# A hybrid encoder layer: the inverse's first X by VectorE's 32x32 turns instead of TensorE products and ScalarE copies

### What is the reference?

```python
def wkv_step(S, inp):
    r_t, w_t, k_t, v_t, a_t, b_t = inp
    sa = jnp.einsum('bhij,bhj->bhi', S, a_t)
    S = S * w_t[:, :, None, :] + sa[..., None] * b_t[:, :, None, :] + v_t[..., None] * k_t[:, :, None, :]
    return S, jnp.einsum('bhij,bhj->bhi', S, r_t)
...
S_fin, y = lax.scan(wkv_step, wkv0.astype(f32), (tm(rh), tm(wh), tm(kh), tm(vh), tm(-kk), tm(kk * ah)))
```

### What does the change do?

XT's transpose X is written by VectorE's 32x32 transpose, straight from SBUF to SBUF, one instruction for each half of the heads (128x256, in squares of 32x32 that are each turned in place). XT at this point has entries only on the diagonal and within pairs of neighbouring tokens, so no entry lies outside the 32x32 squares of the diagonal. The TensorE products, the two PSUM fills and ScalarE's two copies go; a semaphore of its own (`x0_ok`) tells TensorE that X is there.

```diff
-            ("x0'", 0), ("x1'", 2), ("pt1", 6), ("pm1", 4)]
+            ("pt1", 6), ("pm1", 4)]
...
-            def invert_start(j):
-                for g in range(2):
-                    pe.wait_ge(xt0_ok.sem, xt0_ok.n(j, g))
-                    pe.wait_ge(f.read_of(f"x{g}'"), f.before(f"x{g}'", j - 1))
-                    for n, h in heads(g):
-                        mm = square(f"x{g}'", n, h, XT, lambda t, h: id2[t], 0, 0)
-                    mm.then_inc(full(f"x{g}'"), 1)
...
             def level_p(j, l):
                 for g in range(2):
                     if l == 1:
-                        pe.wait_ge(f.read_of(f"x{g}'"), f.nth(f"x{g}'", j - 1))
+                        pe.wait_ge(x0_ok.sem, x0_ok.n(j, g))
...
                 if not last:
-                    invert_start(j + 1)
                     turn_probs(j, 1)
...
-            def inverse_x(j):
-                for g in range(2):
-                    act.wait_ge(f.full_of(f"x{g}'"), f.nth(f"x{g}'", j - 1))
-                    act.activation(X[:, group[g]], h4(out(f"x{g}'")[:, 0:256]), ACT.Copy).then_inc(read(f"x{g}'"), 1)
...
                 if not last:
-                    inverse_x(j + 1)
                     probs_turned(j, 1)
...
+            def inverse_x(j):
+                for g in range(2):
+                    dve.wait_ge(xt0_ok.sem, xt0_ok.n(j, g))
+                    dve.transpose(X[:, group[g]], XT[:, group[g]]).then_inc(x0_ok.sem, 1)
...
                 if j + 2 <= LAST:
                     prep_z(j + 2)
+                if not last:
+                    inverse_x(j + 1)
                 states(j, 1, Ha)
                 normalise(j, 1)
```

More of the change, by code:

```diff
@@ L684, in tile_heads @@
     ez.per, ke_ok.per = 3, 2
-    one_ok, xt0_ok, diag_ok = sem("one_ok", 2), sem("xt0_ok", 2), sem("diag_ok")
+    one_ok, xt0_ok, x0_ok, diag_ok = sem("one_ok", 2), sem("xt0_ok", 2), sem("x0_ok", 2), sem("diag_ok")
     yq_ok, yrs, yg_ok, yb_ok = (sem(n) for n in "yq_ok yrs yg_ok yb_ok".split())
@@ L1057, in _ @@
             pe.wait_ge(setup.st_c.sem, setup.st_c.n(0))
-            invert_start(0)
             pe.wait_ge(setup.weighted.sem, setup.weighted.n(0))
@@ L1336, in _ @@
             sig_log(1)
-            inverse_x(0)
             for j in range(NT):
@@ L1572, in _ @@
             setup.sinks(dve)
+            inverse_x(0)
             dve.wait_ge(setup.zeroed.sem, setup.zeroed.n(1))
```

### Where does the old version spend its time?

How to read it: one execution, slowest core, us unless ns; L and a number is a source line. 1 busy time by engine, 2 the same in 40 slices (tenths; PEclk the granted TensorE clock), 3 DMA queues, 4 the chain that set the end, 5 groups by cost and what they waited for, 6 DMA issues and landing times. The chain is left out here.

```text
span 1555.5 us, 37588 instructions
## 1 busy us (share of the span) xinstructions
PE 1476.7 (95%) x15784; PEld 1408.8 (91%) x15784; DVE 722.2 (46%) x1216; ACT 589.2 (38%) x1231; POOL 150.6 (10%) x177
## 2 busy tenths in 40 slices
PE   6999999589999989989999999999999999999998
PEld 5999999577777777779999999999999999999998
DVE  6123333566666666543453444434443334444344
ACT  7442211256666666543342222332222332223321
POOL 3000000222333232132100000000000000000000
PEclk8999999799999999999999999999999999999999
DMA  7111110100000000321021110101111111101003
GB/s 191 36 49 41 45 49 13 35 3 4 4 3 4 4 17 18 85 74 65 18 83 54 55 54 27 54 27 54 54 34 47 33 48 54 54 27 54 27 0 116
DMA packets 82203, 66.67 MB, mean 43 GB/s; under 512 B 14625, under 2 KB 74187, under 8 KB 82091
## 3 DMA queue, kind: packets, MB, share of 16 engines
q1 hardware_dynamic: 80187, 64.44, 14.0%
q10 hardware_dynamic: 1840, 0.53, 0.2%
q0 software_dynamic: 64, 0.03, 0.0%
HBM read 59.60 MB, written 5.44 MB: 42 GB/s over the span
## 5 line engine op out<-in xcount | busy, mean ns | idle before, releaser
L106 PE MATMUL bank<-upper,w_first 128*128 128x384 f32 (+1 forms) x840 | 276.2, 329 | 4.3 <-DVE a_low L2052 2.9
L108 PE MATMUL bank<-upper,w_first 128*128 128x384 f32 (+1 forms) x840 | 274.5, 327 | 0.0
L2247 DVE TENSOR_TENSOR hT<-hT,bank 128x384 f32<-128x384 f32 (+1 forms) x384 | 198.4, 530 | 122.3 <-PE bank L108 119.8
L106 PE MATMUL bank<-u_hi,dw_hi 128*128 128x384 f32 (+1 forms) x768 | 250.7, 326 | 0.0
L108 PE MATMUL bank<-u_hi,dw_lo 128*128 128x384 f32 (+1 forms) x768 | 250.4, 326 | 0.0
L107 PE MATMUL bank<-u_lo,dw_hi 128*128 128x384 f32 (+1 forms) x768 | 250.3, 326 | 0.0
L2240 DVE TENSOR_TENSOR u_lo<-xn,u_hi 128x320 fp32r<-128x320 f32 (+1 forms) x96 | 51.5, 537 | 294.2 <-ACT u_hi L2202 294.2
L106 PEld LDWEIGHTS bank<-upper,w_first 128*128 128x128 f32 x840 | 158.2, 188 | 5.7 <-DVE a_low L2052 3.2
L106 PE MATMUL bank<-x_hi,w_hi 128*128 128x384 f32 (+1 forms) x480 | 160.4, 334 | 0.3 <-DVE x_lo L336 0.3
L107 PE MATMUL bank<-x_lo,w_hi 128*128 128x384 f32 (+1 forms) x480 | 158.6, 330 | 0.0
L108 PE MATMUL bank<-x_hi,w_lo 128*128 128x384 f32 (+1 forms) x480 | 158.5, 330 | 0.0
(11 more groups left out here) (294 smaller groups left out, 2566.2 us busy)
## 6 DMA issues: line engine op xcount, KB each, us to landing
w_stage<-in_w_up SPq DMA_DIRECT2D x32, 512.0 KB, 4.5
proj<-in_w_down SPq DMA_DIRECT2D x32, 512.0 KB, 4.0
proj<-in_x SPq DMA_DIRECT2D x18, 512.0 KB, 5.4
w_stage<-in_w_in SPq DMA_DIRECT2D x16, 512.0 KB, 3.8
w_stage<-in_w_in SPq DMA_DIRECT2D x8, 256.0 KB, 4.1
out_y_prompt<-w_stage SPq DMA_DIRECT2D x4, 512.0 KB, 2.6
w_stage<-in_w_out SPq DMA_DIRECT2D x6, 256.0 KB, 3.2
w_stage<-in_w_out SPq DMA_DIRECT2D x12, 128.0 KB, 3.4
```

The lines of the kernel that those rows point to most:

```text
L106: pe.matmul(out, hi, x_hi, start=first, stop=False)
L108: return pe.matmul(out, lo, x_hi, start=False, stop=last)
L2247: dve.tensor_tensor(hT[:, m, c:c + n], hT[:, m, c:c + n], bank[dn_bank(b, j)][:, 0:n], ALU.add).then_inc(dn_add.sem, 1)
```

### How long did it take before?

| | before |
|---|---|
| median of 3 runs | 1555.69 us |
| lowest and highest | 1551.27 and 1557.95 us |
| span of the profiled execution | 1555.5 us |
| PE busy | 1476.7 us, 95% |
| DVE busy | 722.2 us, 46% |
| ACT busy | 589.2 us, 38% |
| POOL busy | 150.6 us, 10% |
| mean granted TensorE clock | 0.987 |

### What was predicted before the run?

TensorE's matrix products were taken to fill the kernel. A loss of 0.4 to 2.4 us over eight boundaries and 0.5 to 2 us back at the first start summed to about zero: 1556 us, range 1550 to 1562.

### What happened to the run time?

The edit hardly moved the run time (+0.18%).

| | before | after |
|---|---|---|
| median | 1554.62 us (20 runs) | 1557.53 us (20 runs) |
| lowest and highest | 1551.27 and 1561.45 us | 1552.91 and 1563.78 us |
| span of the profiled execution | 1555.5 us | 1554.6 us |
| PE busy | 1476.7 us | 1470.5 us |
| DVE busy | 722.2 us | 727.4 us |

The ratio of after to before is 1.0018, with a 95% interval of 1.001 to 1.0026: a loss of 2.8 us, within half a per cent. The two profiled spans stand the other way round by 0.9 us; single executions of one kernel lie up to 11 us apart, so the ratio of many runs decides on the loss, and the traces are read for where work stands.

What follows compares the result with a forecast made beforehand.

Steps and rivals of the forecast that it cites:

- Of what is taken away only the 0.61 us: Step boundary: removing products and ScalarE copies saves only the first inverse product's 0.61 us wait for X; TensorE waits for Pr anyway.
- The turns: Step boundary: two VectorE transposes ahead of normalising Pr delay Pr and the inverse by their length, 0.66 to 0.9 us.
- The feared slower case: VectorE's transposes four times slower than a copy: 2.6 us a pair, 16 us over eight boundaries, kernel near 1572 us.
- The sum at a boundary: VectorE's added transposes against the saved 0.61 us: a loss of 0.05 to 0.3 us at each of eight boundaries.
- The first start: Inverse start ahead of the first step: longest wait, 2.5 us, and VectorE has less to do; 0.5 to 2 us back.

Runs made afterwards that it cites:

- a small fill: Changed kernel with transposes moved behind the normalising of Pr and two wide unread products ahead of the turn of the probabilities: 1547.54 us against 1556.16 us, ratio 0.995.

### Why was the prediction right, and what it left out?

**The time: right.** 1556 us were predicted, within 1550 to 1562, with no change to speak of as the likeliest case; 1557.5 us were measured, 0.18% slower (interval 0.1 to 0.26%). That the number lies so close is in part luck: the loss comes from a cost that the prediction put at nothing, and this cost happens to be small beside the range.

**The main cause of the 2.8 us lost is TensorE's clock, not the time that VectorE's new work takes on the path.** A step boundary is the stretch from the last state product of one step to the first inverse product of the next. The identity products that were taken from TensorE had stood in the time in which it waits there for VectorE's normalised probabilities. Without them TensorE was idle for 2.2 us at each boundary, and at some boundaries (three of eight in the profiled execution, none before) the granted clock fell from 2.4 to 1.2 GHz, just as the next step's chain of small products began or shortly before it. The proof is a kernel with the change and with the old products put back into TensorE's queue, their results read by nobody: it took 1554.4 us where the kernel before took 1558.0 us on the same chip, a ratio of 0.9977 (0.9961 to 0.9993) in place of 1.0018 (1.001 to 1.0026), at the same length of the boundary. Three wide products with a constant, also unread, gave 0.9975. The mean granted clock over the timed executions was 0.990 for the kernel before and with either fill, and 0.984 to 0.985 with the change alone. From 1.0018 to 0.9977 or 0.9975 is 6.4 or 6.7 us of 1556, about 4 to 9 us by the intervals.

The Trainium skill, "TensorE: Matmul & The Clock Gate", Part 1: The HAM clock gate, says that the throttled clock is the default and that activity releases it, and that the clock of this gate takes one of two levels. This case's traces agree: apart from the moments of change, the stretches read here are at 1.00 or 0.50, and the half stretches at the boundaries stand at idle times of TensorE of 2.2 and 2.8 us.

**"Of what is taken away only the 0.61 us" that the inverse waited for its X "is on the path": this step failed.** It was right for the chain of waits; the products were never what the next instruction waited for. It was wrong to conclude that taking them away is free. They kept TensorE at its full clock, and one fall of the clock cost 1.53 us in the step behind it (19.9 us from a fixed point at the boundary to the last level of the inverse, against 18.35 us in steps without a fall).

**The turns were placed on the path rightly, and sized rightly.** They were put at 0.33 to 0.45 us each; a pair holds VectorE for 0.69 us, so 0.34 us each, as fast as a copy of the same shape (0.33 us). The Trainium skill, "Vector Engine (DVE) Microarchitecture Reference", section 3.8, says of the transpose that it sustains one element per cycle per lane; that a turn costs what a copy costs agrees with it. The feared slower case, a turn four times as long as a copy and 1572 us, is out by the same row. What was not seen is what their place does to TensorE. In the kernel before 1.6 us lay between the last product on the state and the turn of the probabilities, and the identity products filled most of it. The turns, which hold the probabilities back, make it 2.2 us, all of it idle. With the turns moved behind the normalising the idle time was 1.6 us at seven boundaries (2.6 us at the last), and the clock fell at none of them in the profiled execution. So the missing products and the place of the turns share in the clock's loss.

**The sum at a boundary: small as expected, but of the other sign.** A loss of 0.05 to 0.3 us was expected; a boundary is 4.07 us long in place of 4.14 us, a gain of about 0.07 us at each of seven. The turns hold the turn of the probabilities back by 0.61 us, and the first inverse product follows it 0.68 us sooner (after 0.70 us in place of 1.38 us). Only the last boundary is longer (5.16 us against 4.42): there VectorE waited 0.66 us for GpSimd's XT, and the clock had fallen.

**The first start: right for the first product, and lost again behind it.** 0.5 to 2 us were to come back; from VectorE's instruction RK, ahead of the turns, to the first inverse product it is 2.21 us in place of 2.93 us, 0.7 us. But TensorE's wait there grew from 2.5 to 3.6 us, and the half clock stood from about 310.5 to 318 us in place of 314.5 to 318.5 us. At the last level of the inverse 0.13 us of the gain are left (18.58 us from RK, in place of 18.71 us).

**How the sum closes.** Three falls in the profiled execution are an estimated 4.6 us, at 1.53 us each, with the longer last boundary counted in the third. The seven shorter boundaries give back 0.5 us and the first step 0.1 us. That makes a loss of about 4 us, where 2.8 us were measured (interval 1.6 to 4.0). Waits of TensorE for its own instructions, which the profile puts down to issue, came to 9.4 us in the heads stage in the profiled execution before and to 7.1 us after; they are not in this sum, and one execution of each does not show whether they differ by more than chance. The fills are faster than the kernel before too, by 3.9 us with the wide products (interval 1.7 to 6.1) and by 3.6 us with the old ones. For the wide products the trace shows where: the first step is 2.7 us shorter, because the fill ahead of it kept the clock up there as well, and the seven boundaries give 0.5 us. For the old products the same two places give only 1.0 us; the rest stays open.

**That the turns' place counts was shown apart from the clock.** With the turns moved behind the normalising of the probabilities the boundary is 3.4 to 3.5 us long in place of 4.07 us, and with a small fill besides the kernel took 1547.5 us against 1556.2 us of before, 0.995 (0.9934 to 0.9967). By the ratios that is 3.9 us better than with the wide fill and the turns in their first place, with an interval of 0.5 to 7 us; the boundaries account for 4.3 us. The move without a fill gave 0.9935 (0.9914 to 0.9957), no worse than with one; how much the clock still costs in it stayed open.

### What carries over to other kernels?

Work that is off the path on TensorE can still be what keeps its clock up: before taking products out of a wait, read how long the engine will then stand idle, and look at the granted clock of the stretch behind it. When another engine takes over a step, put its new instructions behind whatever the busiest engine is waiting for, not ahead of it; here that was worth about 4 us with TensorE's idle time filled, and more without. A loss that seems to come from the added work can be tested by putting the removed work back, unread.

### What did the runs show of the hardware that was not expected?

- TensorE's granted clock fell to 1.2 GHz at idle times of 2.2 us, and of 2.75 us at the last boundary, in a stage in which it is busy for 90% of the time (288 of 320 us in the trace of after). It did so at three of eight boundaries in one profiled execution of the changed kernel and at two in the other. In the other kernels' traces idle times of 0.73 us, of 1.64 us and a single one of 2.58 us at the same place stood without a fall.
- The fall need not come in the idle time. Twice in the trace of after the first inverse products still ran at the full clock (from 422.71 and 460.69 us), and the half clock stood from 423.5 and 461.0 us on, over products that were back to back. At the last boundary of both traces of the changed kernel it came within the idle time, about 0.5 us before TensorE had work again (611.2 against 611.65 us, 612.1 against 612.66 us).
- A transpose of 128x256 4-byte elements in 32x32 squares on VectorE, SBUF to SBUF, took 0.34 us from one to the next (0.43 us for one by itself; 18 of them took 0.40 to 0.445 us), about the 0.33 us of a copy.
